# Sixteen of the 21 gate and up tile pairs of each FFN through seven block products in place of eight, with x set aside in DRAM

## The chip, the cores and the metric

The kernel runs on one core of one Trainium2 chip. The metric is the device time of one launch in microseconds (us). Lower is better. The engines of a core are named as the profile names them: PE (matrix multiply, with PEld for its weight loads), DVE (VectorE), ACT (ScalarE), POOL (GpSimd) and SP, which here only issues transfers. All tensors are fp32.

## The reference, cut to what matters

A trunk of two layers (`DEPTH = 2`) takes 512 prompt tokens and 32 sample tokens. Each layer adds three residual terms to x, which is 544 x 1024:

```python
x += 1/2 * postnorm(SwiGLU_1(prenorm(x)))
x += postnorm(W_out [GLA | HGRN2 | mLSTM](prenorm(x)))
x += 1/2 * postnorm(SwiGLU_2(prenorm(x)))

def rmsnorm(x, g):
    return x * lax.rsqrt(jnp.mean(x * x, axis=-1, keepdims=True) + EPS) * g
def swiglu(x, w_gate, w_up, w_down):
    return (jax.nn.silu(x @ w_gate) * (x @ w_up)) @ w_down
```

`D_MODEL = 1024`, `D_FF = 2688`. There are four FFNs in all (two in each layer). The change concerns their products `x @ w_gate` and `x @ w_up`. The mixer between them stays as it is.

## The kernel before

**Layout.** Features lie on the 128 partitions, tokens along the free axis: x is `[128, 8, 544]`, 8 chunks of 128 features. The 544 tokens are worked in two halves of 272 (`HT`), since a PSUM bank takes 512 columns. FFN features are 21 tiles of 128 (`FC = 21`).

**Split products.** Each fp32 product is made from three products of rounded operands: high weight by high x, high weight by low x, low weight by high x. For each 128x128 chunk of weights `pe_step` (L817, matmuls at L823) so issues 3 x 2 = 6 matmuls of 272 columns.

**Weights.** They come in blocks of 128x512 (four chunks, 256 KB). SP loads a block into one of three `w_raw` buffers (`RAW = 3`, L502), and waits for that until the block three places earlier is split (`w_split`). ACT rounds it into one of six `w_hi` buffers (`act_high`, L1406, waits for the load and for `w_used`). POOL subtracts to give `w_lo` (`split`, L732). PE waits on `w_split`.

**One FFN.** A unit is one 128-feature tile of gate or of up: two blocks, 8 chunks, 48 matmuls. Units 0 to 2 (`OPEN = 3`) run while DVE and ACT still make the normalised input `xn_hi`, `xn_lo` (x times gain, not yet divided by its root mean square). Units 3 to 41 follow one another, gate and up of tile t being units 2t and 2t+1. Inside unit 4 PE also sums the squares (`pe_pre_sum`, L837); ACT makes `std` (L1433) and `rstd` (L1435) from that sum, but only behind the roundings of blocks 9 to 13, which stand ahead of it in its own order (`act_open`). From then on DVE multiplies each gate by `rstd` (L2030 or L2034), ACT applies silu (L1577), DVE multiplies by up and by `rstd` again (L2043, L2045), ACT rounds the result into `h_hi` (L1583) and DVE subtracts to give `h_lo` (L2053). The down projection follows: 8 output tiles of six blocks each. Its result is normalised and added to x (L1908, L1935), while the next stage's normalised input is made (L1417, L1894).

Every engine works through its instructions in program order. What stands behind a waiting instruction on the same engine waits with it.

Of the kernel before, what the change touches and what calls it, by code (L numbers as in the profile page):

```python
# [8 lines left out]
F32 = mybir.dt.float32  # L9
# [9 lines left out]
def program(nc, I, O):  # L19
# [33 lines left out]
    B_DN2 = B_UP2 + 4 * FC  # L53
# [18 lines left out]
    OPEN = 3  # L72

# [56 lines left out]
    with ExitStack() as ctx:  # L130
# [97 lines left out]

        s_lin = new("s_lin", [P, NCT, NB, DVA])
# [49 lines left out]
        ps = ctx.enter_context(nc.psum_tensor("ps", [P, 8, 512], F32))  # L279

# [51 lines left out]
        w_used = sem("w_used")  # L332

# [57 lines left out]
        level_done = [sem(f"level_done{g}", ROUNDS) for g in range(2)]  # L391
        advanced = [sem(f"advanced{g}", ROUNDS) for g in range(2)]
        chosen = [sem(f"chosen{g}", MASKED) for g in range(2)]
        rect_kept = [sem(f"rect_kept{g}", 1) for g in range(2)]
        diag_laid = [sem(f"diag_laid{g}", 1) for g in range(2)]
        k_turned = [sem(f"k_turned{g}", 1) for g in range(2)]
        k_kept = [sem(f"k_kept{g}", 1) for g in range(2)]
        own_done = [sem(f"own_done{g}", 1) for g in range(2)]
        carried = [sem(f"carried{g}", 1) for g in range(2)]
        lin_out = [sem(f"lin_out{g}", 1) for g in range(2)]  # L400
        out_kept_a = [sem(f"out_kept_a{g}", 1) for g in range(2)]
        out_kept_v = [sem(f"out_kept_v{g}", 1) for g in range(2)]
        smp_done = [sem(f"smp_done{g}", 1) for g in range(2)]
        smp_kept = [sem(f"smp_kept{g}", 1) for g in range(2)]
        own_s_done = [sem(f"own_s_done{g}", 1) for g in range(2)]
# [8 lines left out]
        sc_arrived = [sem(f"sc_arrived{h}", 16) for h in range(HC)]  # L414
# [123 lines left out]
        def sync_layer(sp, l):  # L538
# [7 lines left out]

            loads(RAW if l == 0 else 0, B_DN1)
            if l:
                sp.wait_ge(state_stored, l * 16 * 10)
# [11 lines left out]
            loads(B_DN1, B_IN + 10)  # L561
# [7 lines left out]
            def load_c(h):  # L569
                sp.dma_start(s_cs[h][:, :, 0:DVC], I["state_mlstm_C"][l:l + 1, :, h].rearrange("a b k v -> k (a b) v")  # L570
                             ).then_inc(sc_arrived[h], 16)
# [42 lines left out]
            loads(B_UP2 + RAW, BLOCKS)  # L614
            wait(state_stored, 16 * 10)
            for h in range(HC):
                wait(cp_stored[h], 16)
            wait(cs_stored, 16 * HC)
# [104 lines left out]
        def pool_layer(pool, l, steps):  # L723
# [4 lines left out]
            def split(i):  # L728
                n = n0 + i
                m = block_size(n) * P  # L730
                pool.wait_ge(w_hi_ready, n + 1)
                pool.tensor_tensor(w_lo[:, n % RING, 0:m], w_raw[:, n % RAW, 0:m],  # L732
# [5 lines left out]

            if l == 0:
                splits(0, 16)  # L740
                for part in range(MASK_PARTS):
                    pool_masks(pool, steps, part)
                    splits(16 + 2 * part, 18 + 2 * part)
                assert steps[0] == MASKS_DONE, steps[0]
                splits(16 + 2 * MASK_PARTS, B_IN + 7)
            else:
                splits(0, B_IN + 7)
# [10 lines left out]
            def expand(g):  # L758

                wait(k_kept[g], 1)  # L760
                if g:
                    wait(own_s_done[0], 1)
# [5 lines left out]
            pool.wait_ge(w_split, n0 + B_IN + 43)  # L768
# [6 lines left out]
            pool.wait_ge(w_split, n0 + B_IN + 49)  # L775
# [31 lines left out]
            splits(B_OUT + RING, BLOCKS)  # L807
# [66 lines left out]
        def pe_opening(pe, v, n0):  # L874
# [3 lines left out]
            for a in range(2):  # L878
# [1758 lines left out]
```

## Time and profile before

| what | us |
|---|---|
| three runs | 2199.15, 2202.42, 2202.24 |
| median of the three | 2202.24 |
| span of the profiled execution, first to last instruction | 2197.7 |
| busy in it: PE / DVE / ACT / POOL | 2177.3 / 897.2 / 793.2 / 952.8 |
| mean granted clock of PE | 0.998 of full |

The profiled execution has no device time of its own on record beside its span. The runs lie 1.5 to 4.7 us above the span, and their median 4.5 us above it. A busy PE in the table is one with a matmul in its pipeline; matmuls overlap, so the pitch from start to start tells what one costs.

### The profile page before, as it was taken

Reading aid. Unit: us, or ns where it says so; the run is one execution under the profiler, and the core shown is the slowest. Engines: PE = TensorE matmul, PEld = TensorE weight load, DVE = VectorE, ACT = ScalarE, POOL = GpSimd, SP = SyncE. Lnnn points to the kernel's source line nnn. Section 1 sums busy time; section 2 is a strip of 40 time slices with the busy share of each in tenths; the row PEclk is TensorE's granted clock in tenths of the full one; section 3 lists DMA queues with packets and bytes.
Section 4 is the critical chain, followed back from the end, with each engine's and each line's share of the span. In section 5 each row is a group of like instructions: output and inputs, shape, how many; then the busy total and the mean of one; then the engine's idle time right before and its main releaser. Section 6 shows DMA issues by size and latency. Waiting matters only on the chain.

```text
span 2197.7 us, 45097 instructions
## 1 busy us (share of the span) xinstructions
PE 2177.3 (99%) x19584; PEld 2128.0 (97%) x19584; DVE 897.2 (41%) x1367; ACT 793.2 (36%) x1483; POOL 952.8 (43%) x801
## 2 busy tenths in 40 slices
PE   8999999999999999999999999999999999999999
PEld 8999999999899999999999999999998899999998
DVE  7332301666457733321263332027654675333113
ACT  5333322534344532332253333235243545333222
POOL 4744444533325544444444444444332345444442
PEclk9999999999999999999999999999999999999999
DMA  4333323322233332323233333333224143333232
GB/s 128 98 88 91 99 87 90 84 70 68 60 92 103 93 90 87 88 83 91 81 94 89 87 88 99 91 86 84 69 59 100 53 116 92 87 88 91 82 91 77
DMA packets 386533, 191.94 MB, mean 87 GB/s; under 512 B 31408, under 2 KB 384960, under 8 KB 386336
## 3 DMA queue, kind: packets, MB, share of 16 engines
q1 hardware_dynamic: 386192, 189.01, 31.0%
q8 instruction: 154, 2.52, 0.5%
q14 instruction: 43, 0.35, 0.1%
q10 hardware_dynamic: 144, 0.06, 0.0%
HBM read 180.26 MB, written 8.75 MB: 86 GB/s over the span
## 4 chain that ended last, share of the span: by engine, by line
PE 93%; DVE 5%; ACT 1%; DMA 1%; issue 0%; SPq 0%; POOL 0%; DVEq 0%; ACTq 0%
PE ps L823 85%; PE ps L1064 1%; DVE xn_lo L1894 1%; DVE numer L2376 1%; DVE x L1908 1%; DVE y_ffn L1904 0%; PE ps L1317 0%; PE ps L1172 0%; PE ps L1214 0%; PE ps L1202 0%; DMA w_raw<-in_w_in 0%; DVE ps L1930 0%; DVE c_st L2349 0%; DMA w_raw<-in_ffn_w_gate 0%; PE ps L1122 0%; DVE x L1935 0%
## 5 line engine op out<-in xcount | busy, mean ns | idle before, releaser
L732 POOL TENSOR_TENSOR w_lo<-w_raw,w_hi 128x512 fp32r<-128x512 f32 (+1 forms) x680 | 886.4, 1308 | 1214.0 <-ACT w_hi L1406 1213.0
L823 PE MATMUL ps<-xn_hi,w_hi 128*128 128x272 f32 x3904 | 855.4, 292 | 5.2 <-DVE xn_lo L1894 4.0
L823 PE MATMUL ps<-xn_hi,w_lo 128*128 128x272 f32 x3904 | 839.7, 289 | 0.0
L823 PE MATMUL ps<-xn_lo,w_hi 128*128 128x272 f32 x3904 | 837.6, 288 | 0.0
L1406 ACT ACTIVATE w_hi<-w_raw 128x512 fp32r<-128x512 f32 (+1 forms) x680 | 415.7, 614 | 1051.6 <-PE ps L823 978.9
L823 PEld LDWEIGHTS ps<-xn_hi,w_hi 128*128 128x128 f32 x3904 | 625.8, 189 | 26.5 <-issue 15.9
L823 PEld LDWEIGHTS ps<-xn_lo,w_hi 128*128 128x128 f32 x3904 | 626.8, 189 | 0.3
L823 PEld LDWEIGHTS ps<-xn_hi,w_lo 128*128 128x128 f32 x3904 | 623.0, 189 | 0.0
L823 PE MATMUL ps<-h_hi,w_hi 128*128 128x272 f32 x1344 | 291.9, 288 | 0.0
L823 PE MATMUL ps<-h_lo,w_hi 128*128 128x272 f32 x1344 | 291.2, 287 | 0.0
L823 PE MATMUL ps<-h_hi,w_lo 128*128 128x272 f32 x1344 | 291.1, 287 | 0.0
L2043 DVE TENSOR_TENSOR gs<-gs,ps 128x544 f32<-128x544 f32 x80 | 57.6, 720 | 388.2 <-PE ps L823 385.3
L823 PEld LDWEIGHTS ps<-h_lo,w_hi 128*128 128x128 f32 x1344 | 215.0, 188 | 0.2
L823 PEld LDWEIGHTS ps<-h_hi,w_hi 128*128 128x128 f32 x1344 | 215.0, 188 | 0.2
L823 PEld LDWEIGHTS ps<-h_hi,w_lo 128*128 128x128 f32 x1344 | 214.9, 188 | 0.0
L1876 DVE TENSOR_TENSOR acc<-acc,gs 128x544 f32<-128x544 f32 (+1 forms) x45 | 34.7, 772 | 321.1 <-ACT gs L1444 320.5
L2045 DVE TENSOR_TENSOR gs<-gs,rstd 128x544 f32<-128x544 f32 x84 | 132.7, 1580 | 2.9
L2034 DVE TENSOR_TENSOR gs<-ps,rstd 128x544 f32<-128x544 f32 x76 | 55.0, 723 | 133.4 <-PE ps L823 133.4
L1583 ACT ACTIVATE h_hi<-gs 128x544 fp32r<-128x544 f32 x84 | 55.3, 659 | 143.8 <-DVE gs L2045 143.8
L2053 DVE TENSOR_TENSOR h_lo<-gs,h_hi 128x544 fp32r<-128x544 f32 x84 | 64.5, 768 | 61.8 <-ACT h_hi L1583 61.5
L2124 DVE TENSOR_TENSOR proj<-ps,rstd 128x544 f32<-128x544 f32 x54 | 39.0, 722 | 73.1 <-PE ps L823 66.7
L1894 DVE SCALAR_TENSOR_TENSOR xn_lo<-x,par,xn_hi 128x272 fp32r<-128x272 f32 x96 | 58.8, 635 | 4.6 <-ACT xn_hi L1417 4.6
(337 smaller groups left out, 1303.2 us busy)
## 6 DMA issues: line engine op xcount, KB each, us to landing
w_raw<-in_ffn_w_gate SPq DMA_DIRECT2D x168, 256.0 KB, 2.9
w_raw<-in_ffn_w_up SPq DMA_DIRECT2D x168, 256.0 KB, 2.9
w_raw<-in_ffn_w_down SPq DMA_DIRECT2D x160, 256.0 KB, 2.8
w_raw<-in_w_in SPq DMA_DIRECT2D x120, 256.0 KB, 2.9
w_raw<-in_w_out SPq DMA_DIRECT2D x32, 256.0 KB, 2.9
s_c<-in_state_mlstm_C SPq DMA_DIRECT2D x8, 512.0 KB, 6.2
out_c_s<-s_c SPq DMA_DIRECT2D x8, 512.0 KB, 5.3
w_raw<-in_ffn_w_down SPq DMA_DIRECT2D x32, 64.0 KB, 1.9
```

What stands on the lines that cost most here:

```text
L732: pool.tensor_tensor(w_lo[:, n % RING, 0:m], w_raw[:, n % RAW, 0:m], w_hi[:, n % RING, 0:m].bitcast(F32), ALU.subtract).then_inc(w_split, 1)
L823: mm = pe.matmul(pair(p)[:, a, :], w[:, q, ws], z[:, k, half(a)], start=(k == 0 and w is w_hi and z is hi), stop=(k == chunks - 1 and w is ...
L1064: mm = pe.matmul(ps[B * j:B * j + n, 4 + hh, at:at + w], proj[rows_, k0 + kt, ts], q, start=True, stop=True)
L1406: act.activation(w_hi[:, n % RING, 0:m], w_raw[:, n % RAW, 0:m], ACT.Copy).then_inc(w_hi_ready, 1)
L1583: act.activation(h_hi[:, t, :], gs[:, t % 3, :], ACT.Copy).then_inc(h_hi_ready, 1)
L1876: dve.tensor_tensor(acc[:, w], gs[:, 0, w] if t == 1 else acc[:, w], gs[:, t % 3, w], ALU.add).then_inc(y_summed, 1)
L1894: dve.scalar_tensor_tensor(xn_lo[:, k, half(a)], x[:, k, half(a)], gain(l, 2 * s, k), xn_hi[:, k, half(a)].bitcast(F32), ALU.mult, ALU.sub ...
L2034: dve.tensor_tensor(halves(g), pair((2 * t) % 3), halves(rstd[:]), ALU.mult).then_inc(gate_scaled, 1)
L2043: dve.tensor_tensor(halves(g), halves(g), pair((2 * t + 1) % 3), ALU.mult).then_inc(up_read, 1)
L2045: dve.tensor_tensor(g, g, rstd[:], ALU.mult).then_inc(h_scaled, 1)
L2053: dve.tensor_tensor(h_lo[:, t, :], gs[:, t % 3, :], h_hi[:, t, :].bitcast(F32), ALU.subtract).then_inc(h_ready, 1)
L2124: dve.tensor_tensor(halves(proj[:, TILE_AT[t], :]), pair(bank_pair(t)), halves(rstd[:]), ALU.mult).then_inc(proj_read, 1)
```

## The change

**The algebra.** For a tile of FFN features the two weight tiles, gate and up, and the two halves of the 1024 input features make a 2x2 matrix of weight blocks (512 x 128 each). The two halves of the input features and the two halves of the tokens make a 2x2 matrix of x blocks. Their product, eight block products, now comes from seven products of sums of blocks. A block product is 4 chunks x 3 passes = 12 matmuls of 272 columns, so a pair goes from 96 matmuls to 84. Tiles 0 to 4 of each FFN (`PLAIN_TILES = 5`, units 0 to 9) stay as they were; tiles 5 to 20 are the 16 pairs (`PAIRS = 16`).

**What is added.** Sums of x blocks: seven operands of 128 x 4 x 272, each with a high and a low part, from x times gain times `rstd`. DVE makes the sums and all low parts (`x_mix`, `x_lows`), ACT the high parts (`act_x_operands`). They need room: two of them overwrite half of x, so x first goes to DRAM (`x_aside`) and comes back after the last pair (`sync_x_back`). Sums of weight blocks: four additions of 128x512 for each pair (`w_mix`, on DVE). All seven low parts of a pair's weights are now made on DVE (`w_lower`), the seven high parts on ACT. Products are combined by four copies from PSUM on ACT (`keep`) and on DVE by `first_sum`, two `second_sum` and `combine`.

**What is moved.** The subtraction that makes h's low part goes from DVE to POOL (`low`, now L901). POOL makes low parts of weights only for the plain blocks and for down. POOL's masks for the mixer, made once, go from the up stage of the first FFN to its down stage. SP's wait for the mixer's stores goes ahead of the second FFN's loads from the fourth block on. Groups of semaphores are merged into one each, with counts to match.

```diff
+    PLAIN_TILES = 5
+    PAIRS = FC - PLAIN_TILES
+    PRODUCTS = 7
+    A11, A22MINUS21, MIXED2, A12, A11MINUS21, MIXED4, A22 = range(PRODUCTS)
...
+        def sync_up(sp, l, which, n):
...
+            put(0)
+            sync_load(sp, n_up + 9)
+            put(1)
+            sync_load(sp, n_up + 10)
+            put(2)
+            sync_load(sp, n_up + 11)
+            put(3)
+            sync_load(sp, n_up + 12)
+            for j in (0, 2, 3):
+                sync_load_pair(sp, l, which, 0, j)
+            for i in range(13, 16):
+                sync_load(sp, n_up + i)
...
+                def low(t):
+                    hi, lo = h_tile(t)
+                    buf = t % 3 if t < PLAIN_TILES else (t - PLAIN_TILES) % 2
+                    pool.wait_ge(h_hi_ready, f0 + t + 1)
+                    pool.tensor_tensor(lo, gs[:, buf, :], hi.bitcast(F32), ALU.subtract).then_inc(h_ready, 1)
...
+                def product(k, bank, before_chunk=None):
+                    pe.wait_ge(w_low, PRODUCTS * done + k + 1)
+                    pe_product(pe, n + k, w_slot(w, k, after), k, bank, k in (A11, A22MINUS21, A12), before_chunk)
...
+                product(A11, z, (lambda c: pe.wait_ge(x_op_ready, ops0 + 7 * c + 7)) if w == 0 else None)
+                product(A22MINUS21, second_col)
+                pe.wait_ge(z_kept, 4 * done + 1)
+                product(MIXED2, z)
+                product(A12, first_col)
+                pe.wait_ge(z_kept, 4 * done + 3)
+                product(A11MINUS21, z)
+                product(MIXED4, second_col)
+                pe.wait_ge(z_kept, 4 * done + 4)
+                product(A22, z)
...
+                high(i + 5)
+                act.wait_ge(h_ready, f0 + PLAIN_TILES + w - 1)
+                keep(A11, gs[:, w % 2, half(0)], z)
+                high(i + 6)
+                h_high(PLAIN_TILES + w - 1)
...
+                act.wait_ge(first_summed, pairs0 + w + 1)
+                act.activation(gs[:, w % 2, half(0)], gs[:, w % 2, half(0)], ACT.Silu).then_inc(silu_kept, 1)
+                keep(A11MINUS21, mixed[:, half(1)], z)
...
             gate(0)
             gate(1)
+            x_mix(0)
             up(0)
             up(1)
-            low(0)
-            low(1)
-            for t in range(2, FC):
-                gate(t)
-                up(t)
-                low(t)
+            x_mix(1)
+            x_lows(0)
+            gate(2)
+            up(2)
+            x_lows(1)
+            x_mix(2)
+            gate(3)
+            w_mix(0)
+            x_mix(3)
+            x_lows(2)
+            up(3)
+            w_lower(0, 0)
+            w_lower(0, 1)
+            x_lows(3)
+            gate(4)
+            w_lower(0, 2)
+            w_lower(0, 3)
+            w_lower(0, 4)
+            up(4)
+            for w in range(PAIRS):
+                more = w + 1 < PAIRS
+                w_lower(w, 5)
+                if w:
+                    combine(w - 1)
+                w_lower(w, 6)
+                if more:
+                    w_mix(w + 1)
+                    w_lower(w + 1, 0)
+                    w_lower(w + 1, 1)
+                first_sum(w)
+                if more:
+                    w_lower(w + 1, 2)
+                second_sum(w, 1)
+                if more:
+                    w_lower(w + 1, 3)
+                second_sum(w, 0)
+                if more:
+                    w_lower(w + 1, 4)
```

**SP at the opening of the first FFN, before.** The loads of weight blocks stand one behind the other.

```order
L502 DMA w_raw<-in_ffn_w_up 128x4x128 [waits w_split] x2
L502 DMA w_raw<-in_ffn_w_gate 128x4x128 [waits w_split] x2
...
L502 DMA w_raw<-in_ffn_w_up 128x4x128 [waits w_split] x2
...
L502 DMA w_raw<-in_ffn_w_gate 128x4x128 [waits w_split] x2
```

After the change, from block 8 on, `x_aside` rows are the puts of x, and rows with names that begin with `spare` are blocks of the first pair:

```order
L587 DMA w_raw<-in_ffn_w_gate 128x4x128 [waits w_split]
L614 DMA x_aside<-x 256x1x544 [waits x_kept]
L587 DMA w_raw<-in_ffn_w_gate 128x4x128 [waits w_split]
L614 DMA x_aside<-x 256x1x544
L587 DMA w_raw<-in_ffn_w_up 128x4x128 [waits w_split]
...
L587 DMA w_raw<-in_ffn_w_gate 128x4x128 [waits w_split]
L603 DMA spare_f_135<-in_ffn_w_gate 128x4x128
L603 DMA spare_f_149<-in_ffn_w_up 128x4x128
L603 DMA spare_f_140<-in_ffn_w_up 128x4x128
L587 DMA w_raw<-in_ffn_w_gate 128x4x128 [waits w_split]
```

Four puts of 256 rows x 544 x 4 bytes (557 KB each) and three blocks of the first pair now stand ahead of block 13.

**DVE for one tile of the up stage, before.** One tile takes four instructions.

```order
L2034 TENSOR_TENSOR gs<-ps,rstd 128x544 [waits h_ready,w_used]
L2043 TENSOR_TENSOR gs<-gs,ps 128x544 [waits w_used,silu_done]
L2045 TENSOR_TENSOR gs<-gs,rstd 128x544 [waits up_read]
L2053 TENSOR_TENSOR h_lo<-gs,h_hi 128x544 [waits h_hi_ready]
```

After the change, from the combination of one pair (L2462) on: L2420 to L2434 are the sums of weight blocks, L2440 is `w_lower`, L2446 the first sum, L2452 and L2455 the second sums.

```order
L2462 SCALAR_TENSOR_TENSOR gs<-gs 128x544 [waits second_summed,silu_kept]
L2440 TENSOR_TENSOR w_lo<-w_lo_f,w_hi 128x512 [waits w_hi_ready]
L2420 TENSOR_TENSOR spare_f_66<-spare_f_135,spare_f_149 128x512 [waits w_used,q_arrived0_0]
L2422 TENSOR_TENSOR spare_f_149<-spare_f_149,spare_f_140 128x512 [waits q_arrived0_1]
L2428 TENSOR_TENSOR w_raw<-spare_f_66,spare_f_140 128x512 [waits w_mixed,w_used]
L2434 TENSOR_TENSOR w_raw<-w_raw,spare_f_69 128x512 [waits w_mixed,w_used]
L2440 TENSOR_TENSOR spare_134<-spare_f_135,w_hi 128x512 [waits w_hi_ready]
L2440 TENSOR_TENSOR spare_65<-spare_f_66,w_hi 128x512 [waits w_hi_ready]
L2446 TENSOR_TENSOR gs<-gs,ps 128x272 [waits z_kept,w_used]
...
L2452 TENSOR_TENSOR rstd<-rstd,p_kept 128x272 [waits z_kept]
...
L2455 TENSOR_TENSOR rstd<-rstd,ps 128x272 [waits w_used]
```

Sixteen instructions for a pair have taken the place of four for a tile, and the first sum stands behind four sums and three or four low parts of weights.

**DVE behind `rstd`, after.** These rows (one of the four `x_mix`, and one of the four `x_lows`) stand where DVE before had only its four instructions for a tile:

```order
L2383 SCALAR_TENSOR_TENSOR stage<-x,par,rstd 128x544 x2
L2386 TENSOR_TENSOR x_ops_f<-stage 128x2x272 [waits x_normed]
L2390 SCALAR_TENSOR_TENSOR x<-x_ops_f,stage 128x272 [waits x_mixed,x_put0]
L2393 SCALAR_TENSOR_TENSOR x<-x,stage 128x272 [waits x_mixed]
L2399 TENSOR_TENSOR x_first<-stage,x_first 128x272 [waits x_op_hi]
L2401 TENSOR_TENSOR x_ops<-stage,x_ops 128x2x272
L2404 TENSOR_TENSOR x_ops<-x_ops_f,x_ops 128x2x272 [waits x_op_hi]
L2406 TENSOR_TENSOR x_r<-x,x_r 128x2x272
```

What moved with them: the subtraction of L2053 is POOL's now, in a row of its own between POOL's low parts of the plain weights (`L901 TENSOR_TENSOR h_lo<-gs,h_hi 128x544 [waits h_hi_ready]`).

## Rows read from the trace of the kernel before

**Rows 1.** The chain that ended last: by engine and line; one link of it.
```profile
PE 93%; DVE 5%; ACT 1%; DMA 1%; issue 0%; SPq 0%; POOL 0%; DVEq 0%; ACTq 0%
PE ps L823 85%; PE ps L1064 1%; DVE xn_lo L1894 1%; DVE numer L2376 1%; DVE x L1908 1%; DVE y_ffn L1904 0%; PE ps L1317 0%; PE ps L1172 0%; PE ps L1214 0%; PE ps L1202 0%; DMA w_raw<-in_w_in 0%; DVE ps L1930 0%; DVE c_st L2349 0%; DMA w_raw<-in_ffn_w_gate 0%; PE ps L1122 0%; DVE x L1935 0%
...
747.02 345.09 PE ps L823 x2757
```

**Rows 2.** Stretches of the second FFN: busy time by engine, clock, DMA.
```profile
core 0: us, PE busy (x) PEld busy (x) DVE busy (x) ACT busy (x) POOL busy (x), PEclk, DMA share, GB/s
748.50:781.00 32.50, 32.50 (x262) 32.50 (x261) 14.59 (x19) 14.11 (x22) 15.00 (x12) 1.00 0.35 101
781.00:985.00 204.00, 204.00 (x1631) 204.00 (x1630) 65.08 (x66) 63.65 (x102) 86.97 (x68) 1.00 0.30 87
```

**Rows 3.** PE's timeline, second FFN: start, length, engine, line, operands, count.
```profile
736.87 0.41 PE L823 MATMUL ps<-xn_hi,w_hi 128*128 128x272 f32 x2
...
745.87 1.15 PE L837 MATMUL ps<-acc,ones 128*128 128x272 f32 x4
...
779.93 0.41 PE L823 MATMUL ps<-xn_hi,w_hi 128*128 128x272 f32 x2
```

**Rows 4.** ACT's timeline in the second FFN, around unit 3.
```profile
735.96 0.37 ACT L1457 ACTIVATE gs<-ps 128x272 f32<-128x272 f32 x1
736.24 0.62 ACT L1406 ACTIVATE w_hi<-w_raw 128x512 fp32r<-128x512 f32 x1
...
746.40 0.63 ACT L1406 ACTIVATE w_hi<-w_raw 128x512 fp32r<-128x512 f32 x1 [1.32 <-DMA w_raw<-in_ffn_w_gate]
747.05 0.71 ACT L1433 ACTIVATE std<-ps,eps_t 128x544 f32<-128x544 f32 x1
747.80 0.66 ACT L1435 ACTIVATE rstd<-std 128x544 f32<-128x544 f32 x1
```

**Rows 5.** SP's timeline in the second FFN (issues of loads).
```profile
721.51 15.13 SPq L502 DMA_DIRECT2D w_raw<-in_ffn_w_gate  x2
```

**Rows 6.** DMA issues: count, KB each, median us to landing.
```profile
w_raw<-in_ffn_w_gate SPq DMA_DIRECT2D x168, 256.0 KB, 2.9
```

**Rows 7.** The first microseconds in stretches, columns as in rows 2.
```profile
7.81:11.22 3.41, 1.21 (x14) 0.94 (x12) 2.55 (x5) 2.81 (x6) 2.36 (x2) 1.00 1.08 327
11.22:14.64 3.42, 2.89 (x13) 2.92 (x14) 3.42 (x6) 2.90 (x7) 1.57 (x2) 0.50 0.95 234
...
0.00:10.00 10.00, 4.15 (x25) 3.57 (x25) 3.03 (x6) 2.87 (x4) 2.15 (x9) 1.00 0.85 246
```

**Rows 8.** DVE's timeline behind rstd in the second FFN.
```profile
748.49 1.36 DVE L2030 TENSOR_TENSOR gs<-gs,rstd 128x544 f32<-128x544 f32 x2 [2.71 <-ACT rstd L1435]
...
752.62 0.72 DVE L2045 TENSOR_TENSOR gs<-gs,rstd 128x544 f32<-128x544 f32 x1
753.26 1.53 DVE L2053 TENSOR_TENSOR h_lo<-gs,h_hi 128x544 fp32r<-128x544 f32 x2
```

**Rows 9.** DVE's and POOL's timelines at the end of tile 4's up.
```profile
780.20 0.72 DVE L2043 TENSOR_TENSOR gs<-gs,ps 128x544 f32<-128x544 f32 x1 [5.36 <-PE ps L823]
780.96 1.81 DVE L2045 TENSOR_TENSOR gs<-gs,rstd 128x544 f32<-128x544 f32 x1
...
780.90 1.28 POOL L732 TENSOR_TENSOR w_lo<-w_raw,w_hi 128x512 fp32r<-128x512 f32 x1 [1.72 <-ACT w_hi L1406]
```

**Rows 10.** Groups by line and shape: count, busy us, mean ns, idle before.
```profile
L2045 DVE TENSOR_TENSOR gs<-gs,rstd 128x544 f32<-128x544 f32 x84 | 132.7, 1580 | 2.9
...
L1935 DVE TENSOR_TENSOR x<-x,ps 128x272 f32<-128x272 f32 x38 | 14.8, 426 | 0.0
```

**Rows 11.** The first FFN: PE's, SP's and ACT's timelines.
```profile
36.83 0.42 PE L823 MATMUL ps<-xn_hi,w_hi 128*128 128x272 f32 x2
...
31.62 0.37 SPq L502 DMA_DIRECT2D w_raw<-in_ffn_w_gate  x1
...
44.70 0.66 ACT L1435 ACTIVATE rstd<-std 128x544 f32<-128x544 f32 x1
```

More of the change, by code:

```diff
@@ L72, in program, with plain, split_by @@
     OPEN = 3
+    PLAIN_BLOCKS = BLOCKS - 2 * PRODUCTS * PAIRS
+    assert (2 * PLAIN_TILES - 1) % 3 == 0 and PAIRS >= 4 and PAIRS % 2 == 0
+    def plain(n):
+        l, i = divmod(n, BLOCKS)
+        skipped = sum(min(max(i - up - UP_PLAIN, 0), PRODUCTS * PAIRS) for up in (B_UP1, B_UP2))
+        assert not any(up + UP_PLAIN <= i < up + UP_ITEMS for up in (B_UP1, B_UP2))
+        return l * PLAIN_BLOCKS + i - skipped
+    def split_by(n):
+        return plain(n) + 1
     def block_of(i):
@@ L506, in sync_start, with sync_x_back @@
+        def sync_x_back(sp, n_dn):
+            sp.wait_ge(w_used, n_dn)
+            for c in range(4):
+                sp.dma_start(x[:, c:DC:4, :], x_aside[:, c:DC:4, :]).then_inc(x_back, 16)
         def sync_start(sp):
@@ L926, in pe_ffn @@
             pe_opening(pe, v, n_up)
-            for i in range(OPEN, 2 * FC):
+            g0 = PLAIN_TILES * (2 * l + which)
+            for i in range(OPEN, 2 * PLAIN_TILES):
                 t = i // 2
@@ L1274, in joint_outs @@
                 wait(sc_ready, 1)
-                for h in range(HC):
-                    wait(sc_arrived[h], 16)
+                wait(sc_arrived, 16 * HC)
                 for b in range(NB):
@@ L2024, in dve_ffn @@
             n_up = l * BLOCKS + (B_UP1, B_UP2)[which]
+            n_dn = n_up + UP_ITEMS
+            g0 = PLAIN_TILES * (2 * l + which)
+            done0 = 2 * l + which
+            pairs0 = PAIRS * done0
+            after = plain(n_dn)
             def gate(t):
@@ L2043, in up, with x_mix @@
                     dve.tensor_tensor(halves(g), halves(g), pair((2 * t + 1) % 3), ALU.mult).then_inc(up_read, 1)
-                dve.wait_ge(up_read, f0 + t + 1)
+                dve.wait_ge(up_read, g0 + t + 1)
                 dve.tensor_tensor(g, g, rstd[:], ALU.mult).then_inc(h_scaled, 1)
-            def low(t):
-                if which == 1 and t == 9:
+            def x_mix(c):
+                b = c % 2
+                if which == 1 and c == 0:
                     dve.wait_ge(state_stored, 16 * 10 * l + 16 * 6)
@@ L2051, in low @@
                         dve.wait_ge(cp_stored[h], 16 * (l + 1))
-                dve.wait_ge(h_hi_ready, f0 + t + 1)
-                dve.tensor_tensor(h_lo[:, t, :], gs[:, t % 3, :], h_hi[:, t, :].bitcast(F32), ALU.subtract).then_inc(h_ready, 1)
+                    dve.wait_ge(cs_stored, 16 * HC * (l + 1))
+                for j in range(2):
+                    dve.scalar_tensor_tensor(stage[:, b, 2 * j:2 * j + 2, :], halves(x[:, c + 4 * j, :]), gain(l, 4 * which, c + 4 * j),
+                                             halves(rstd[:]), ALU.mult, ALU.mult).then_inc(x_normed, 1)
@@ new lines, in w_lower, with first_sum @@
+            def w_lower(w, k):
+                n = n_up + UP_PLAIN + PRODUCTS * w + k
+                slot = w_slot(w, k, after)
+                dve.wait_ge(w_hi_ready, n + 1)
+                dve.tensor_tensor(slot, w_sum(w, k, after), w_hi[:, n % RING, :].bitcast(F32), ALU.subtract).then_inc(w_low, 1)
+            def first_sum(w):
+                g = gs[:, w % 2, half(0)]
+                dve.wait_ge(w_used, n_up + UP_PLAIN + PRODUCTS * w + A12 + 1)
+                dve.wait_ge(z_kept, 4 * (pairs0 + w) + 1)
+                dve.tensor_tensor(g, g, ps[:, FIRST_COLS[w % 2], 0:HT], ALU.add).then_inc(first_summed, 1)
```

532 lines of the change are left out of this document (406 added, 126 removed).

## The prediction, made before the changed kernel was run

> **What bounds the kernel now.** The chain of waits first. It is PE for 93% of the span, 85% by the one matmul line, and one link of it, 345.09 us, is 2757 matmuls without a break [rows 1]: 0.1252 us each. The stretches say the same of the stage that changes: in both, PE is busy for the whole of it at the full clock, while DVE is busy for 14.59 of 32.50 us in the first and 65.08 of 204.00 us in the second, ACT and POOL for less than half [rows 2]. PE's own timeline gives the pitch again: from 736.87 to 745.87 us stand 72 matmuls, 0.125 us each [rows 3]. So a matmul that is taken away counts in full, and work on DVE is free until PE waits for it. The question is whether PE still waits for nothing.
>
> **Term 1, matmuls removed.** 12 for each of 16 pairs in each of 4 FFNs are 768, at 0.1252 us: -96.1 us. A pair goes from 12.02 to 10.51 us, a product of 12 takes 1.502 us.
>
> **The price of DVE's work.** Three values carry the rest.
> - An instruction on two SBUF operands of 544 columns lasts 0.72 us, but one that does not need the result before it starts 0.64 us behind it (752.62 to 753.26 [rows 8]). For 512 columns that is 0.60 us, and 0.69 us with a hand-over where it does need it. For 272 columns one lasts 0.43 us [rows 10]; I take a pitch of 0.35.
> - A hand-over between engines costs 0.03 us (rstd ends at 748.46 [rows 4], DVE starts at 748.49 [rows 8]), and 0.10 where two waits stand ahead (a unit's last matmul ends 0.16 after the next unit's first starts, at 780.09 [rows 3]; DVE starts at 780.20 [rows 9]).
> - While POOL subtracts two SBUF operands, such an instruction of DVE stands still. At 780.96 it lasts 1.81 us in place of 0.72, and POOL's own ran from 780.90 for 1.28; the one in front of it, with a PSUM operand, kept its 0.72 [rows 9]. Over 84 cases the mean is 1.58 [rows 10]. The hold is 1.09 for 512 columns, and 1.15 is my estimate for 544. Nothing in the trace shows DVE's new kinds (a product with a scalar and two tensors on 544 columns) against POOL: the bounds are no hold, and POOL's whole 1.28. I take 1.1 to 1.15, since all DVE's new work but gates, ups and PSUM sums has two SBUF operands.
>
> **Term 2, the first pair's wait for the x operands.** In the second FFN unit 3 starts at 736.87 and the pairs could start at 779.93, after seven units [rows 3]; the fourth x operand is wanted 9 matmuls later, at 781.06.
> - When rstd comes. ACT makes it behind block 13, which it gets as it lands (an idle of 1.32 that the load ended), then 0.63, 0.71 and 0.66, to 748.46 [rows 4]. SP now puts more ahead of that block. From 736.27, where block 9 was issued (the end of the pair of issues at 721.51, less one issue of 0.37 [rows 5, 11]), the queue carries blocks 9 to 13, three blocks of the first pair and three of the four puts (the first can go before). The rates seen are 327 GB/s at best, and 246 over ten microseconds [rows 7]; 256 KB take 0.80 to 1.07 us, a put of 557 KB 1.70 to 2.26. Eight blocks and three puts are 11.5 to 15.3; I take the middle, 13.1. A load lands 2.9 after its issue [rows 6], so some 2.0 behind its turn: 751.4, and rstd at 753.3. The delay is 4.8 (3.5 to 7.0).
> - What DVE does from rstd to the last operand. Gates 0 and 1: 1.28. Ups 0 to 3, 0.76 and 0.64 each (the second needs the first's result): 5.6. Gates 2, 3: 1.3. Four `x_mix`, each two products of 544 with the hand-over behind (1.37), a difference of 544 (0.75) and two of 272 that hang on one another (1.03): 12.6. Four `x_lows`, one of 272 and three of 544: 9.1. Four weight sums 2.6, two low parts 1.2. Together 33.7.
> - POOL's work in that stretch: low parts of blocks 14 to 19 and four of h, 10 holds, 11.0. DVE ends at 753.3 + 44.7 = 798.0, and PE waits 16.9 us.
> - Layer 1's two FFNs open alike, and there too the queue decides. In the first FFN block 9 goes out 5.2 us ahead of unit 3 and not 0.6, and rstd ended 8.53 after the unit's start instead of 11.59 [rows 11]; the queue then puts rstd some 4.6 earlier, so 12.3. Together 63.
>
> **Term 3, the end of the first pair.** Product A22 waits for the copy of A11MINUS21, behind the silu that waits for `first_sum`. From the last x operand PE needs 0.38 + 5 x 1.502 + 0.17 (a hand-over and a matmul's pitch for the weight load, an estimate) = 8.06. DVE needs gate 4 0.65, three low parts 1.80, up 4 1.40, two low parts 1.20, four sums 2.59, two low parts 1.20 and the sum 0.43, one hold 1.15: 10.4; ACT's silu 0.31 and copy 0.37, PE 0.17: 11.3. A wait of 3.2, four times: 13.
>
> **Term 4, every later pair.** From the end of A11's last matmul: ACT's copy at 0.10, the rounding 0.28 later (735.96 to 736.24), to 1.00 [rows 4]. DVE's low part 6 at 1.03, the sums at 1.63, 2.23, 2.83 and 3.62, two low parts from 4.22, `first_sum` from 5.42 to 5.85. POOL's low part of h falls into this, since it follows ACT's next rounding: 7.00. Silu 0.31, copy 0.37, PE 0.17: 7.85. PE would come to A22 at 5 x 1.502 - 0.16 = 7.35. A wait of 0.50 in 14 pairs of 4 FFNs: 28. Without the hold the chain ends at 6.70 and PE waits for nothing; the wait begins at a hold of 0.65.
>
> **What costs nothing.** POOL's new work in the stage (21 low parts of h in place of 64 of weight blocks) lies beside PE, and so do the merged semaphores, which only change a count. A pair loads four blocks as before. x comes back while PE runs down, 1008 matmuls or 126 us; four transfers without that cover would cost up to 4 x 2.26 us in each FFN. The masks move to a stage of the same FFN in which POOL makes one low part for each block as it did before; without that cover they would hold the first mixer once.
>
> **The sum.** -96.1 + 63 + 13 + 28 = +8. Against the profiled span of 2197.7 that is 2205.6; the median lies 4.5 above the span, so **2210 us**.
>
> **The rivals.**
> - *POOL does not hold DVE here* (the other side). Then term 2 is 33.7 from 753.3, 5.9 in three FFNs and 1.3 in the first: 19; term 3 falls to 2.1 each: 8; term 4 to nothing. -96 + 19 + 8 = -69: 2133 us. For it: in the stall shown POOL was first by 0.06 us [rows 9]; where DVE runs without a pause, POOL's instruction may be the one that waits, and no row shows which. Against it: the mean of 1.58 over 84 cases [rows 10]. The balance is reached at a hold of about 1.0, so a little less than I take makes the kernel faster. 30%.
> - *The puts do not delay rstd*, because SP issues them while the queue is idle. Then term 2 is 12.1 in three FFNs and 9.0 in the first, 45: 2192 us. For it: DMA is at 0.35 of its share in this stretch [rows 2]. Against it: the eight blocks and puts stand in one queue ahead of block 13. 10%.
> - *DVE does not overlap its instructions.* Each then takes its whole length and a hand-over: 4.5 more in term 2, 1.2 in term 3, and 0.72 (six instructions) in each later pair: 18 + 5 + 40, so 2273 us. For it: in 8 of 11 instructions of a pair a wait stands ahead, and each could cost as the two waits above did. Against it: 0.64 behind an instruction of 0.72, with a wait ahead [rows 8]. The Trainium skill, "VectorE: DVE Perf Modes", section "The DRAIN you can't avoid", says that the next operation doesn't start until the pipe is empty; by it the sum would be this rival's, but the 0.64 of this trace disagrees with it. 22%.
>
> In all of them a PE that waits may get a lower clock: after a stretch with 1.21 of 3.41 us busy the next ran at 0.50, the half of 2.4 GHz [rows 7]. At each of four entries that would add 1 to 2 us, which the ranges hold.
>
> **How the numbers follow.** My forecast has 38%, with a range of its own of 2195 to 2232, from a hold of 0.95 to 1.28 and a delay of 3.5 to 7.0. From these cases 0.2% (4.4 us) about 2202.2 is what a measurement can tell from no change. Faster: the first rival, most of the second and a little of the forecast, 0.40. Same: 0.11. Slower: the rest of the forecast and the third, 0.49. The range of 2126 to 2270 leaves out the lower edge of the first rival and half of the third.
>
> **What would show it.** PE idle before the first pair's fourth chunk, 12 to 17 us, ended by L2406; before A22 of each first pair 3 us and of later ones 0.5, ended by ACT's copy. Low parts on DVE of 1.7 to 1.8 us where POOL works, 0.6 to 0.7 elsewhere. Block 13 landing at 15 us behind block 9's issue. I am wrong in term 4 if PE shows no idle from the second pair on, in term 2 if the idle at the entry is under 8 us.

## The result and the profile after

The changed kernel takes 2220.57 us (median of four runs, 2219.9 to 2220.97) against 2201.4 us for the kernel before on the same chip (four runs, median): a ratio of 1.0088, with a 95% interval of 1.0073 to 1.0103. It is slower by 0.9%, clear of the noise. The forecast was 2210, its own range 2195 to 2232. The profiled span is 2218.9 us, 21.2 above that of before; the medians are 19.2 apart, since the profiled execution of before was one of its faster ones.

The page's busy times and the first two lines of its chain, after:

```profile
PE 2124.3 (96%) x18816; PEld 2058.5 (93%) x18816; DVE 1380.0 (62%) x2195; ACT 1009.4 (45%) x2059; POOL 777.8 (35%) x629
...
PE 62%; DVE 20%; issue 9%; ACT 7%; DMA 1%; SPq 1%; POOL 0%; DVEq 0%; ACTq 0%
PE ps L1001 43%; PE ps L1013 12%; ACT w_hi L1641 3%; DVE spare L2440 2%; DMA w_raw<-in_ffn_w_gate 1%; DVE stage L2383 1%; PE ps L1281 1%; DVE w_lo_f L2420 1%; DVE w_raw L2428 1%; DVE w_raw_r L2440 1%; DVE w_lo_f L2428 1%; DVE gs L2446 1%; DVE spare_f L2420 1%; DVE w_lo L2440 1%; DVE xn_lo L2209 1%
```

The 768 matmuls are gone (18816 in place of 19584), but the chain is no longer PE's alone: 62% in place of 93% [rows 1], and DVE and ACT hold 27% of it. POOL has 0% of the chain, and yet POOL's instructions set part of the time, as the experiments show: an instruction that holds up another engine's instruction leaves no trace of itself in a chain of waits.

The entry of the second FFN in stretches, and then the steady pairs (columns as in rows 2):

```profile
748.50:781.00 32.50, 26.33 (x177) 25.74 (x176) 23.32 (x26) 14.81 (x24) 15.60 (x11) 0.86 0.45 140
812.00:974.00 162.00, 156.27 (x1217) 153.00 (x1216) 144.62 (x221) 95.37 (x203) 26.91 (x14) 1.00 0.32 92
```

In the first stretch PE was busy throughout before [rows 2]; now it stands for 6 us of it, at a granted clock of 0.86. In the steady pairs DVE is busy for 144.62 of 162.00 us.

The second FFN's entry on PE, from the start of unit 3 on (its timeline, with what ended each idle time; the last row is a stretch, with PE's granted clock third from the end):

```profile
744.29 0.41 PE L1001 MATMUL ps<-xn_hi,w_hi 128*128 128x272 f32 x2
...
766.46 0.82 PE L1001 MATMUL ps<-xn_hi,w_hi 128*128 128x272 f32 x2 [3.05 <-DVE gs L2371]
...
778.42 0.52 PE L1001 MATMUL ps<-xn_hi,w_hi 128*128 128x272 f32 x2 [3.11 <-DVE gs L2362]
...
801.03 0.49 PE L1013 MATMUL ps<-x_first,w_hi 128*128 128x272 f32 x2 [2.82 <-DVE spare L2440]
...
804.85 0.82 PE L1013 MATMUL ps<-x_first,w_hi 128*128 128x272 f32 x2 [2.44 <-DVE x_r L2406]
805.47 0.43 PE L1013 MATMUL ps<-x_first,spare 128*128 128x272 f32 x1
...
816.10 0.52 PE L1013 MATMUL ps<-x_ops,w_hi 128*128 128x272 f32 x2 [0.93 <-ACT gs L1856]
...
805.47:809.76 4.29, 4.29 (x20) 4.29 (x20) 4.21 (x7) 3.46 (x8) 0.23 (x1) 0.50 0.22 63
```

The first product waits, then its fourth chunk, for L2406 as forecast; A22 waits for ACT's copy (L1856). Unit 3 starts at 744.29 here, so the fourth chunk comes 60.56 us behind it, where 44.19 was possible. PE is idle sooner than forecast, too: units 6 and 7 (766.46 and 778.42) wait for DVE's up and gate.

SP (the issue of block 9), ACT and DVE where that wait comes from (timelines):

```profile
743.67 0.37 SPq L587 DMA_DIRECT2D w_raw<-in_ffn_w_gate  x1
...
757.87 0.63 ACT L1623 ACTIVATE w_hi<-w_raw 128x512 fp32r<-128x512 f32 x1 [2.84 <-DMA w_raw<-in_ffn_w_gate]
758.41 0.70 ACT L1680 ACTIVATE std<-ps,eps_t 128x544 f32<-128x544 f32 x1
759.14 0.66 ACT L1682 ACTIVATE rstd<-std 128x544 f32<-128x544 f32 x1
...
759.83 1.36 DVE L2355 TENSOR_TENSOR gs<-gs,rstd 128x544 f32<-128x544 f32 x2 [7.79 <-ACT rstd L1682]
...
767.08 3.66 DVE L2383 SCALAR_TENSOR_TENSOR stage<-x,par,rstd 128x544 f32<-128x544 f32 x2
770.77 1.69 DVE L2386 TENSOR_TENSOR x_ops_f<-stage 128x544 f32<-128x544 f32 x1
...
784.85 1.47 DVE L2383 SCALAR_TENSOR_TENSOR stage<-x,par,rstd 128x544 f32<-128x544 f32 x2
786.35 0.72 DVE L2386 TENSOR_TENSOR x_ops_f<-stage 128x544 f32<-128x544 f32 x1
...
804.08 0.71 DVE L2406 TENSOR_TENSOR x_r<-x,x_r 128x544 fp32r<-128x544 f32 x1
```

Rstd ends at 759.80, 15.5 us behind unit 3 (11.59 before, 16.4 forecast), behind a block 13 that ACT waited 2.84 us for and got 14.2 us behind the issue of block 9 (15 forecast). From there to the last x operand DVE needs 44.99 us; the forecast was 44.7. The same two instructions (L2383) take 3.66 us at 767.08, and 1.47 at 784.85. POOL's timeline tells the two apart:

```profile
766.60 3.56 POOL L901 TENSOR_TENSOR h_lo<-gs,h_hi 128x544 fp32r<-128x544 f32 x2 [6.72 <-ACT h_hi L1833]
770.12 3.50 POOL L885 TENSOR_TENSOR w_lo<-w_raw,w_hi 128x512 fp32r<-128x512 f32 x2
...
782.28 1.43 POOL L901 TENSOR_TENSOR h_lo<-gs,h_hi 128x544 fp32r<-128x544 f32 x1 [1.35 <-ACT h_hi L1833]
789.40 3.40 POOL L885 TENSOR_TENSOR w_lo<-w_raw,w_hi 128x512 fp32r<-128x512 f32 x2 [5.69 <-ACT w_hi L1623]
```

POOL works at 767 and not at 785. A steady pair on DVE, POOL and PE (DVE has 15 instructions for a pair, not sixteen as said above):

```profile
843.32 0.68 DVE L2420 TENSOR_TENSOR spare_f<-spare_f,spare_f 128x512 f32<-128x512 f32 x1
843.92 1.86 DVE L2422 TENSOR_TENSOR spare_f<-spare_f,spare_f 128x512 f32<-128x512 f32 x1
845.70 0.68 DVE L2428 TENSOR_TENSOR w_raw<-spare_f,spare_f 128x512 f32<-128x512 f32 x1
846.48 0.69 DVE L2434 TENSOR_TENSOR w_raw<-w_raw,spare_f 128x512 f32<-128x512 f32 x1
847.09 1.29 DVE L2440 TENSOR_TENSOR spare<-spare_f,w_hi 128x512 fp32r<-128x512 f32 x2
848.29 0.43 DVE L2446 TENSOR_TENSOR gs<-gs,ps 128x272 f32<-128x272 f32 x1
...
843.30 1.92 POOL L901 TENSOR_TENSOR h_lo<-gs,h_hi 128x544 fp32r<-128x544 f32 x1 [9.22 <-ACT h_hi L1833]
...
848.90 0.29 PE L1013 MATMUL ps<-x_r,w_lo 128*128 128x272 f32 x1
849.52 0.52 PE L1013 MATMUL ps<-x_ops,w_hi 128*128 128x272 f32 x2 [0.34 <-ACT rstd L1856]
849.88 0.29 PE L1013 MATMUL ps<-x_ops,w_lo 128*128 128x272 f32 x1
```

The sum at 843.92 takes 1.86 us where its neighbours take 0.68, beside POOL's one instruction of the pair, which runs from 843.30. It stands in the chain to the first sum (848.29), so A22 comes late: 849.52 is 0.62 us behind the matmul before it, where 0.125 is the pitch, a wait of 0.50. So it is in every later pair of all four FFNs but the last, for which DVE prepares no further pair.

### The profile page after: what moved, and what is told of

It reads as the page before. It is cut to its first block, busy times and chain, and to the rows that moved or that the text cites. A ratio compares the mean times of both kernels' runs of the same rounds, so it can differ in the third digit from the quotient of the medians.

```text
span 2218.9 us, 45502 instructions
## 1 busy us (share of the span) xinstructions
PE 2124.3 (96%) x18816; PEld 2058.5 (93%) x18816; DVE 1380.0 (62%) x2195; ACT 1009.4 (45%) x2059; POOL 777.8 (35%) x629
## 3 DMA queue, kind: packets, MB, share of 16 engines
q8 instruction: 149, 2.44, 0.4%
## 4 chain that ended last, share of the span: by engine, by line
PE 62%; DVE 20%; issue 9%; ACT 7%; DMA 1%; SPq 1%; POOL 0%; DVEq 0%; ACTq 0%
PE ps L1001 43%; PE ps L1013 12%; ACT w_hi L1641 3%; DVE spare L2440 2%; DMA w_raw<-in_ffn_w_gate 1%; DVE stage L2383 1%; PE ps L1281 1%; DVE w_lo_f L2420 1%; DVE w_raw L2428 1%; DVE w_raw_r L2440 1%; DVE w_lo_f L2428 1%; DVE gs L2446 1%; DVE spare_f L2420 1%; DVE w_lo L2440 1%; DVE xn_lo L2209 1%
## 5 line engine op out<-in xcount | busy, mean ns | idle before, releaser
L885 POOL TENSOR_TENSOR w_lo<-w_raw,w_hi 128x512 fp32r<-128x512 f32 (+1 forms) x424 | 561.3, 1334 | 759.2 <-ACT w_hi L1623 757.6
L1001 PE MATMUL ps<-xn_hi,w_hi 128*128 128x272 f32 x2368 | 549.7, 298 | 34.9 <-DVE gs L2362 17.6
L1001 PE MATMUL ps<-xn_hi,w_lo 128*128 128x272 f32 x2368 | 532.0, 291 | 0.0
L1001 PE MATMUL ps<-xn_lo,w_hi 128*128 128x272 f32 x2368 | 531.7, 291 | 0.0
L1001 PEld LDWEIGHTS ps<-xn_hi,w_hi 128*128 128x128 f32 x2368 | 391.6, 192 | 58.0 <-DVE gs L2362 18.5
L1013 PE MATMUL ps<-x_ops,w_hi 128*128 128x272 f32 x2048 | 403.0, 293 | 23.5 <-ACT gs L1856 14.0
L1001 PEld LDWEIGHTS ps<-xn_lo,w_hi 128*128 128x128 f32 x2368 | 392.6, 192 | 0.3
L1001 PEld LDWEIGHTS ps<-xn_hi,w_lo 128*128 128x128 f32 x2368 | 391.1, 192 | 0.0
L1013 PEld LDWEIGHTS ps<-x_ops,w_hi 128*128 128x128 f32 x2048 | 325.2, 191 | 36.6 <-ACT gs L1856 20.9
L2191 DVE TENSOR_TENSOR acc<-acc,gs 128x544 f32<-128x544 f32 (+1 forms) x45 | 35.2, 782 | 319.3 <-ACT gs L1691 318.7
L901 POOL TENSOR_TENSOR h_lo<-gs,h_hi 128x544 fp32r<-128x544 f32 x52 | 94.9, 1828 | 390.6 <-ACT h_hi L1833 390.6
L1013 PE MATMUL ps<-x_r,w_hi 128*128 128x272 f32 x1024 | 199.4, 290 | 0.0
L2440 DVE TENSOR_TENSOR w_lo<-w_lo_f,w_hi 128x512 fp32r<-128x512 f32 x192 | 132.3, 689 | 29.8 <-ACT w_hi L1641 27.3
L901 POOL TENSOR_TENSOR xn_lo<-gs,xn_hi 128x544 fp32r<-128x544 f32 x32 | 57.0, 1780 | 260.0 <-ACT xn_hi L1833 260.0
```

The lines of the kernel that those rows point to most:

```text
L885: pool.tensor_tensor(w_lo[:, q % RING, 0:m], w_raw[:, q % RAW, 0:m], w_hi[:, n % RING, 0:m].bitcast(F32), ALU.subtract).then_inc(w_split, 1)
L901: pool.tensor_tensor(lo, gs[:, buf, :], hi.bitcast(F32), ALU.subtract).then_inc(h_ready, 1)
L1001: mm = pe.matmul(pair(p)[:, a, :], w, z[:, half(a)], start=(k == 0 and j == 0), stop=(k == chunks - 1 and j == 2))
L1013: mm = pe.matmul(ps[:, bank, 0:HT], w, z, start=(first and c == 0 and j == 0), stop=(c == 3 and j == 2), skip_group_check=not first)
L2191: dve.tensor_tensor(acc[:, w], gs[:, 0, w] if t == 1 else acc[:, w], gs[:, t % 3, w], ALU.add).then_inc(y_summed, 1)
L2440: dve.tensor_tensor(slot, w_sum(w, k, after), w_hi[:, n % RING, :].bitcast(F32), ALU.subtract).then_inc(w_low, 1)
```

## The experiments

Each was measured beside the kernel before on the same chip. Those of the first four share their runs of before (median 2200.68).

**e1: POOL's instruction later in the pair.**

```diff
                     pool.wait_ge(h_hi_ready, f0 + t + 1)
+                    if PLAIN_TILES - 1 <= t < FC - 1:
+                        pool.wait_ge(first_summed, PAIRS * (2 * l + which) + t - PLAIN_TILES + 2)
                     pool.tensor_tensor(lo, gs[:, buf, :], hi.bitcast(F32), ALU.subtract).then_inc(h_ready, 1)
```

> POOL's low part of h for tiles 4 to 19 waits for the first sum of the pair then running; nothing else moves. Theory (POOL's instruction holds DVE in the chain from A11 to the first sum): the wait before A22 (0.50 us and a slow restart of 0.10 in each of 56 pairs, 34 us, and about 1.1 us in each first pair) goes, since the chain without the hold ends 0.65 us before PE comes: 2180 to 2187 us. Rival (the chain is long by DVE's own 11 instructions on weights and the hold doesn't matter, or the same hold only moves to the second sums): 2215 to 2222 us.

Measured: 2182.29 us, ratio to before 0.9915 (0.990 to 0.993). One added wait makes the changed kernel 38 us faster, and faster than the kernel before. DVE and POOL in a pair of this run (timelines; lines are two higher than in the changed kernel):

```profile
904.23 0.68 DVE L2422 TENSOR_TENSOR w_lo_f<-w_raw,w_lo_f 128x512 f32<-128x512 f32 x1
904.84 0.68 DVE L2424 TENSOR_TENSOR w_lo_f<-w_lo_f 128x512 f32<-128x512 f32 x1
...
908.04 0.43 DVE L2448 TENSOR_TENSOR gs<-gs,ps 128x272 f32<-128x272 f32 x1
...
909.25 1.34 DVE L2454 TENSOR_TENSOR gs<-gs,p_kept 128x272 f32<-128x272 f32 x1 [0.18 <-ACT gs L1858]
...
908.61 1.68 POOL L903 TENSOR_TENSOR xn_lo<-gs,xn_hi 128x544 fp32r<-128x544 f32 x1 [8.86 <-DVE gs L2448]
```

The hold is still there, on a 272-column sum that takes 1.34 in place of 0.44, but it now lies behind the first sum, in time that DVE would have spent waiting. PE's wait before A22 is gone from the later pairs, and a pair takes 10.53 us in place of 11.15. The time lies in the theory's range. So it is not the hold itself that costs, but its place in the chain.

**e2: the same POOL instruction twice.**

```diff
...
+                    if t >= PLAIN_TILES:
+                        pool.tensor_tensor(lo, gs[:, buf, :], hi.bitcast(F32), ALU.subtract).then_inc(low_once, 1)
+                        pool.wait_ge(low_once, PAIRS * (2 * l + which) + t - PLAIN_TILES + 1)
                     pool.tensor_tensor(lo, gs[:, buf, :], hi.bitcast(F32), ALU.subtract).then_inc(h_ready, 1)
```

> POOL makes the low part of h of tiles 5 to 20 twice, one behind the other, where it stands in the changed kernel. Theory (hold): each later pair's wait grows by one more hold of 1.1 to 1.3 us, in 56 pairs 62 to 73 us: 2282 to 2294 us, with the wait before A22 at 1.6 to 1.8 us. Rival (no hold; POOL is not a bound): 2218 to 2223 us.

Measured: 2285.5 us, ratio 1.0387 (1.0371 to 1.0402). The wait before A22 is 1.67 us in the profile and a pair 12.31 us. DVE and POOL in a pair (timelines):

```profile
909.93 1.86 DVE L2426 TENSOR_TENSOR spare_f<-spare_f,spare_f 128x512 f32<-128x512 f32 x1
911.70 1.85 DVE L2432 TENSOR_TENSOR w_raw<-spare_f,spare_f 128x512 f32<-128x512 f32 x1
...
909.31 1.92 POOL L903 TENSOR_TENSOR h_lo<-gs,h_hi 128x544 fp32r<-128x544 f32 x1 [8.62 <-ACT h_hi L1837]
911.31 1.70 POOL L905 TENSOR_TENSOR h_lo<-gs,h_hi 128x544 fp32r<-128x544 f32 x1
```

Two sums are now long. The second POOL instruction costs 65 us over 56 pairs, 1.16 us each; the price of a hold was forecast as 1.15. The time lies in the theory's range.

**e3: three puts and the first pair's loads behind block 13.**

```diff
             put(0)
-            sync_load(sp, n_up + 9)
+            for i in range(9, 14):
+                sync_load(sp, n_up + i)
             put(1)
...
             put(3)
-            sync_load(sp, n_up + 12)
             for j in (0, 2, 3):
                 sync_load_pair(sp, l, which, 0, j)
-            for i in range(13, 16):
+            for i in range(14, 16):
```

> Three of the four puts of x and the first pair's loads go behind block 13's load; one put stays first. Theory (the puts and pair loads ahead of block 13 delay rstd by some 4 us, and DVE is the bound from rstd to the last x operand): rstd comes 3 to 4 us earlier after unit 3's start in each FFN and the first pair as much earlier: 2205 to 2210 us. Rival (the queue is not what delays rstd, or x_mix then waits for the puts): 2218 to 2223 us.

Measured: 2206.29 us, ratio 1.0027 (1.0018 to 1.0037), 14 us below the changed kernel. Rstd ends 11.53 to 12.86 us behind unit 3 in the four FFNs, against 14.24 to 15.77 in the changed kernel and 11.53 to 12.79 in the kernel before: what was moved is the whole of the delay. In the second FFN (ACT's timeline; unit 3 starts at 740.49):

```profile
750.59 0.63 ACT L1621 ACTIVATE w_hi<-w_raw 128x512 fp32r<-128x512 f32 x1 [2.03 <-DMA w_raw<-in_ffn_w_gate]
751.12 0.70 ACT L1678 ACTIVATE std<-ps,eps_t 128x544 f32<-128x544 f32 x1
751.85 0.66 ACT L1680 ACTIVATE rstd<-std 128x544 f32<-128x544 f32 x1
```

Rstd ends at 752.51, 12.0 behind unit 3. DVE still takes 44.98 to 45.45 us from there: the puts, now later, hold nothing up. What was gained at rstd, 3.2 us on average, is gained at the fourth chunk.

**e4: no work for POOL between rstd and the last x operand.** POOL leaves out `low(0)` to `low(3)` and the low parts of blocks 14 to 19, and DVE makes them:

```diff
+            def plain_lower(i):
...
+                dve.tensor_tensor(w_lo[:, q % RING, :], w_raw[:, q % RAW, :], w_hi[:, n % RING, :].bitcast(F32),
+                                  ALU.subtract).then_inc(w_split, 1)
...
             up(1)
+            low(0)
+            low(1)
+            plain_lower(14)
+            plain_lower(15)
             x_mix(1)
             x_lows(0)
             gate(2)
+            plain_lower(16)
             up(2)
+            plain_lower(17)
             x_lows(1)
+            low(2)
             x_mix(2)
             gate(3)
+            plain_lower(18)
+            plain_lower(19)
...
             gate(4)
+            low(3)
```

> Between rstd and the last x operand POOL has nothing to do: the low parts of blocks 14 to 19 and of h's tiles 0 to 3 are made on DVE. Theory (each POOL instruction there holds DVE for 1.09 to 1.15 us, while the same work on DVE costs 0.60 to 0.64): 5 us less in each FFN: 2198 to 2203 us. Rival (a hold costs DVE less than the work itself): 6.2 us more in each FFN, 2243 to 2248 us.

Measured: 2206.06 us (2205.07 to 2211.14), ratio 1.0026 (1.0015 to 1.0038): 14.5 less, where 20 was expected. The theory's range is missed by 3 us. DVE has nine more instructions in that stretch and needs 40.4 us for it in three FFNs (40.9 in the first) in place of 45.0 (45.5). So the 4.6 us are there, but part comes back: the tenth, `low(3)`, now stands on DVE between the last x operand and the first sum, A22 starts 11.8 us behind that operand in place of 11.3, and the first pair's wait before A22 is 2.04 to 2.37 us in place of 1.07 to 1.40. In three FFNs a stretch at half clock follows that longer wait, and the second pair takes 11.81 to 12.40 us there. (The profiled execution is the slowest of the seven, at 2211.14.)

**e5: e1, e3 and e4 together.** This run was measured beside runs of before with a median of 2199.96.

> The edits of e1_low_late, e3_puts_behind and e4_lows_on_dve together. Theory (three separate places: the later pairs, rstd, DVE's stretch behind rstd): the gains add, 38 + 14 + 14 us off 2220.6, so 2148 to 2160 us; PE's wait at the entry falls to about 8 us in each FFN. Rival (PE's lower clock after its waits, which the waits on DVE hide in the changed kernel, comes to the front when these shrink): 2160 to 2175 us, with PE at half clock for 5 us or more in each FFN and no wait behind it.

Measured: 2150.2 us (2148.25 to 2151.59, five runs), ratio 0.9775 (0.9761 to 0.9788). The three gains add up to 67 us, and 70 are measured, in the theory's range; this version beats both kernels. Rstd comes 11.53 to 12.88 behind unit 3, the fourth chunk 52.0 to 53.4, which is 7.8 to 9.2 later than possible (about 8 expected), and no pair but the first waits. The rival's time is missed by 10 us: PE does run at half clock in each entry, but a wait before A22 is left in all four first pairs (0.36 to 1.21 us).

**e6: matmuls that serve nothing where PE waits.** Before units 6 and 8, the first product and its fourth chunk PE multiplies x by itself into bank 7:

```diff
+            def filler(count):
+                pe.wait_ge(rstd_ready, v + 1)
+                for j in range(count):
+                    pe.matmul(ps[:, 7, 0:HT], xn_hi[:, 0, 0:P], xn_hi[:, 1, 0:HT], start=True, stop=True)
...
+                if i in (6, 8):
+                    filler(16 if i == 6 else 20)
...
```

> The changed kernel with matmuls that serve nothing (68 in each FFN, into a PSUM bank that nobody reads) where PE waits at the entry: 16 before unit 6, 20 before unit 8, 16 before the first product and 16 before its fourth chunk. They take 0.125 us each out of waits of 2.4 to 5.8 us, so that PE is idle for less and may keep its full clock. Theory (PE's lower clock is hidden, since DVE sets the end of the entry): the clock in the profile rises and the wait before the first pair's A22 grows by as much as PE gains, 2218 to 2224 us. Rival (half clock for some 38 us in the four FFNs costs its half, 19 us): 2200 to 2210 us.

Measured: 2224.77 us (before: 2200.57), ratio 1.0107 (1.0091 to 1.0124), not told apart from the changed kernel's 1.0088, and just above the theory's range. The mean granted clock rose from the changed kernel's 0.983 (view of the cores, this run):

```profile
die 0 (median of its cores): 2222.6 us, clock 0.990
```

0.007 of 2222.6 us is 15.6 us of full clock won back, and none of it is in the time. The test is not clean: the extra matmuls overran their waits, so that the fourth chunk started 1.2 to 2.1 us behind its operand, 6.5 us in all, and the 20 ahead of unit 8 came where PE had work, since its long wait (5.84 us) stood ahead of unit 7. But counted from rstd to the first matmul behind the last pair, the first and the fourth FFN take as long as in the changed kernel to within 0.1 us (225.0 and 224.5), though the stretch at half clock in their first pair is gone; neither the better clock nor the overrun shows there. The second and third take 1.5 us more, and in them a stretch at half clock now follows the wait before the first pair's A22. That wait grew from 1.07 to 1.40 us to 1.28 to 2.25. A22 itself starts 11.29 to 11.31 us behind the last x operand in all four FFNs of this run, as in the changed kernel.

## Why the prediction was right

**The sum.** The span's +21.2 us against the forecast's +8, term by term. The measured ones are worked out from the starts of PE's matmuls in the changed kernel's trace: what a stretch takes over 0.1252 us for each matmul, summed over four FFNs.

| term | forecast | measured |
|---|---|---|
| 768 matmuls (by count) | -96.1 | -96.1 |
| entry, to the fourth chunk's start | +63 | +64.6 |
| first pair from there on | +13 | +13.8 |
| 14 later pairs | +28 | +35.2 |
| everything else | 0 | +3.7 |

**Term 1** holds: with no wait a pair takes 10.53 us in e1 and e5, and 10.51 was forecast.

**Term 2** holds in both parts. The entry is late by 16.1 to 16.6 us in three FFNs (16.9 forecast) and by 15.6 in the first, where I had 12.3. That difference is a row that I read wrongly. The prediction took 36.83 [rows 11] for the start of unit 3 in the first FFN. In every FFN the sum of squares comes 72 matmuls or 9.0 us behind that start, and here it comes at 42.84, so unit 3 started 3 us sooner (PE's timeline before):

```profile
33.83 0.42 PE L823 MATMUL ps<-xn_hi,w_hi 128*128 128x272 f32 x2
```

Rstd then ended 11.53 us behind unit 3 and not 8.53, and block 9 went out 2.2 us ahead of it and not 5.2. Read so, the prediction's own argument gives 15.3 for the first FFN and 66 for the term, which is 64.6.

That the puts and the first pair's loads delay rstd is shown by e3, and the rival in which the puts delay nothing falls with it. POOL's part of DVE's 45 us is shown by e4: nine more instructions of 0.60 to 0.64 us and a stretch 4.6 us shorter make the ten holds worth 10.1 us (an estimate from these), where 11.0 was forecast, and DVE's own work 34.9, where 33.7 was; that the sum came out at 45.0 for 44.7 is in part luck. The sign that I named, 12 to 17 us of idle ended by L2406, came only in part: in the second FFN PE is idle for 11.4 us in four places, of which 2.44 end with L2406, and most of the rest goes at half clock (766.46 to 772.19, for one). The end of the entry doesn't depend on that, since DVE sets it.

**Term 3** was right in its sum, and wrong in what it is made of: 3.2 us of wait were forecast for each first pair, and the wait is 1.07 to 1.40. But the first pair is late by 3.45 to 3.48 us in all four FFNs, since PE ran at half its clock from 805.47 to 809.76 (granted clock 0.50) after its idle time, and loses there what it doesn't wait. That the sum stays is due to DVE, which sets when A22 can start: 11.29 to 11.31 us behind the last x operand in all four FFNs, where 11.3 was forecast, and the same in e6, where PE's clock in the first pair is another.

**Term 4** was mis-sized: 35.2 us for 28, a quarter more. The wait was forecast as 0.50 us and is 0.50 to 0.52 in 55 of the 56 pairs (0.59 in one); what I left out is that PE's second matmul behind the wait comes 0.23 us after the first in place of 0.125. That is 0.10 in each pair, and 6 of the 13 us that the sum lacks.

**The rest** of the 13 is in stages that the change leaves alone (3.7), and it varies from one execution to the next. The opening of the first FFN is 2.0 us longer to the sum of squares (44.86 against 42.84); over the traces of the changed kernel and e1 to e6 that time runs from 43.07 to 44.87. From the sum of squares ahead of the first layer's mixer to that of the second FFN it is 1.7 us longer (322.98 against 321.27), and a stretch of half clock (557.15 to 560.56) stands in this profile and none in that of before. The other traces sort in the same way: with such a stretch 323.63 and 323.70 us (e4, e3), without it 321.68 to 322.01 (e1, e2, e5, e6). Why it falls in one execution and not in another was not tried.

**How much was luck.** The direction had hardly more than even chances, 0.49 for slower and 0.40 for faster. The sum is 13.2 us short, and the forecast time only 10.6, because two errors offset each other: the forecast added 4.5 from the span to the device time, while every execution with both on record shows 1.7 to 2.1 (2220.84 and 2218.9 for the profiled one). The 4.5 compared a fast execution's span with the median of other runs.

**The rivals.** That POOL doesn't hold DVE is refuted by e1 and e2 from both sides. That DVE doesn't overlap its instructions is refuted by the trace: 843.32 and 843.92, 0.60 apart, for instructions of 0.68; by the sentence that the prediction cites from the section "The DRAIN you can't avoid" of "VectorE: DVE Perf Modes" in the Trainium skill the next would have to wait for the pipe. The prediction left out how that paragraph ends, that a next operation "that is not held starts earlier" (held there means made to wait for all earlier ones, not held by POOL), and with that the trace agrees. The balance that the prediction named, a hold of about 1.0 us where 1.1 was taken, was close: the second POOL instruction of e2 priced the hold at 1.16, and the ten of the entry come to 1.0 each by e4.

**The clock** was put at 1 to 2 us for each entry, on top of the sum. It is larger (the mean went from 0.998 to 0.983) and costs less, since DVE sets the end of each entry and of each first pair; e6 won part of the clock back and no time. Where DVE doesn't set the end it costs: in e1 two first pairs have no wait before A22 left and are 2.4 and 2.7 us late all the same.

## What to carry to other kernels

Fewer matmuls pay only while the engines that feed PE keep their place in the chain: look for the one chain from a product's end to the next product that needs it, and add up its instructions with every hold. An instruction on another engine that takes part in no chain can set the time, by holding one that does; before taking it away, try to move it to where the held engine waits anyway, which cost one wait here and gave 38 us. Loads behind which a small critical result stands should not share their queue with transfers that can come later.

## What the runs showed of the hardware that was not expected

- DVE's products with a scalar and two tensors are held by POOL as its plain ones are: two of 544 columns took 3.66 us beside POOL and 1.47 without. The 272-column sum of e1 takes 1.34 us in place of 0.44. The Trainium skill, "SBUF — State Buffer", section "Who interferes with whom", says that a DVE instruction with two SBUF inputs contends with a GpSimd instruction that reads SBUF; the rows agree.
- POOL is held too: its 544-column subtraction took 1.43 us at 782.28, and 1.92 at 843.30, where DVE's sum that started 0.02 us behind it kept its 0.68.
- After its wait before A22 PE's second matmul starts 0.23 us behind its first, in all 56 pairs, where 0.125 is the pitch at full clock; in e1, where the wait is gone, it is 0.12 to 0.13.
- PE went to half its clock, 1.2 GHz, in each entry behind waits between 2.6 and 5.8 us, though not behind each of them, and worked at it for 3.3 to 5.7 us (one such stretch of before is in [rows 7]); waits of 0.5 us in every later pair left it at 1.00.
